# The real half of the SSM output tables: from VectorE to GpSimd and ScalarE

**Profiler page.** The page is one execution under the profiler, slowest core; times in us unless marked ns, Lnnn a source line. Parts: engine busy times, 40 slices in busy tenths (PEclk is TensorE's granted clock), DMA queues, the critical chain, the costliest instruction groups (busy, mean ns, idle before and its releaser), DMA issues.

```text
span 1581.5 us, 29910 instructions; the slowest of 8 cores (1567.6 to 1581.5 us)
## 1 busy us (share of the span) xinstructions
PE 1289.1 (82%) x11094; PEld 706.3 (45%) x11094; DVE 889.4 (56%) x1651; ACT 467.0 (30%) x829; POOL 381.2 (24%) x601
## 2 busy tenths in 40 slices
PE   3658788846555986599669999889999999999994
PEld 2325544534343443255445554445445545544442
DVE  5676377726452577775303589877432243244786
ACT  2337432211211673336534300213202302301321
POOL 5313108786888810000000000000000000001343
PEclk8889999878776997799879999999999999999998
DMA  9734542477864311063484335002302202203112
GB/s 181 174 74 136 152 141 85 138 261 213 270 185 159 66 39 41 20 173 130 144 222 129 54 133 147 1 27 50 58 0 54 51 4 54 54 1 67 67 67 80
DMA packets 58586, 162.13 MB, mean 103 GB/s; under 512 B 14687, under 2 KB 31423, under 8 KB 50093
## 3 DMA queue, kind: packets, MB, share of 16 engines
q1 hardware_dynamic: 44061, 100.02, 19.6%
q0 software_dynamic: 6320, 41.44, 14.2%
q10 hardware_dynamic: 8064, 18.77, 3.6%
HBM read 159.86 MB, written 38.72 MB: 126 GB/s over the span
## 4 chain that ended last, share of the span: by engine, by line
PE 51%; DVE 17%; POOL 10%; issue 9%; DMA 6%; ACT 3%; SPq 2%; DVEq 1%; ACTq 0%; POOLq 0%
PE PS L1185 19%; PE PS L1203 15%; PE PS L1194 6%; PE PS L1383 4%; POOL XH L1008 2%; POOL XH L1007 2%; POOL SCR L1005 2%; DMA XJ<-usc 2%; POOL SCR L1006 2%; PE PS L1217 2%; DVE LN L2006 1%; DMA W<-wall 1%; DMA WSL<-winsc 1%; DVE R L2170 1%; DVE LNA L1990 1%
## 5 line engine op out<-in xcount | busy, mean ns | idle before, releaser
L1203 PE MATMUL PS<-WSL,H 128*128 128x512 bf16 x1088 | 241.5, 379 | 9.6 <-DVE H L2128 9.6
L999 POOL DMA_DIRECT2D WSL<-wall x26 | 14.3, 550 | 822.0 <-PE PS L1203 314.8
L1441 ACT ACTIVATE H<-PS,VECS 128x432 bf16<-128x432 f32 (+1 forms) x160 | 98.1, 621 | 314.8 <-PE PS L1185 314.8
L1203 PEld LDWEIGHTS PS<-WSL,H 128*128 128x128 bf16 x1088 | 106.0, 98 | 138.9 <-issue 11.6
L1194 PE MATMUL PS<-XB,WSL 128*128 128x440 bf16 (+1 forms) x800 | 156.7, 352 | 11.9 <-DMA W<-wall 7.3
L2202 DVE TENSOR_TENSOR R<-PS,R 128x512 f32<-128x512 f32 x136 | 93.9, 691 | 124.9 <-PE PS L1203 124.9
L2128 DVE TENSOR_TENSOR H<-H 128x432 bf16<-128x432 bf16 (+1 forms) x160 | 69.4, 444 | 131.3 <-ACT H L1441 130.9
L1185 PE MATMUL PS<-X,WSL 128*128 128x432 bf16 (+1 forms) x640 | 126.7, 361 | 5.6 <-DVE X L2184 5.6
L1185 PE MATMUL PS<-X,WS 128*128 128x432 bf16 (+1 forms) x640 | 119.8, 347 | 0.4 <-DVE R L2202 0.4
L1194 PEld LDWEIGHTS PS<-XB,WSL 128*128 128x128 bf16 x800 | 76.7, 97 | 84.9 <-issue 16.2
L1194 PE MATMUL PS<-XB,W 128*128 128x440 bf16 (+1 forms) x480 | 105.4, 374 | 9.1 <-DVE GL L1913 9.1
(11 more groups left out here) (217 smaller groups left out, 2073.6 us busy)
## 6 DMA issues: line engine op xcount, KB each, us to landing
WSL<-wall POOLq DMA_DIRECT2D x26, 1024.0 KB, 10.1
X<-gsc ACTq DMA_DIRECT2D x24, 523.0 KB, 7.7
WSL<-winsc SPq DMA_DIRECT2D x12, 1024.0 KB, 7.2
WA<-winsc SPq DMA_DIRECT2D x8, 1024.0 KB, 6.2
XS<-xp SPq DMA_DIRECT2D x15, 512.0 KB, 9.9
R<-xp SPq DMA_DIRECT2D x15, 512.0 KB, 5.5
yp<-R SPq DMA_DIRECT2D x15, 512.0 KB, 2.6
WS<-wall POOLq DMA_DIRECT2D x5, 1024.0 KB, 8.5
```

What stands on the lines that cost most here:

```text
L1203: ins = MM(PS[:, b, :], lhsT=cols(act, 128 * r, 128)[:, kc, :], rhs=wm[:, kc, :], start=(kc == 0 and bias is None), stop=(kc == 7))
L1441: return ACT.activation(out=out, in_=in_, func=func, bias=bias, scale=scale)
```

**Timings so far.**

| | us |
|---|---|
| runs | 1722.57, 1592.68, 1583.16 (median 1592.68) |
| profiled execution | 1582.58 |
| its span, slowest core (core 0) | 1581.5 |
| spans of the others | 1567.6 to 1577.8 |
| busy: TensorE, VectorE, ScalarE, GpSimd | 1289.1, 889.4, 467.0, 381.2 |

**Computes.**

```
abar       = exp(dt * (a_re + i*a_im))                 # per group and state
h[l]       = abar * h[l-1] + bbar * u[l]               # complex scan over the tokens
y[l]       = Re(C h[l]) + D * u[l]
za         = gelu(y) * sigmoid(gelu(y) @ w_glu + b_glu)
branch A   = za @ w_a_out
branch B   = silu(layer_norm(causal_depthwise_conv31(glu(x)))) @ w_b_out + b
mix        = (sigmoid(gate_a) * A + sigmoid(gate_b) * B) @ w_o + b_o
x          = LN1(alpha * x + mix);  x = LN2(alpha * x + relu(x @ w1 + b1)^2 @ w2 + b2)
```

**Patch.** The real half leaves VectorE. A new function `pre_c` in GpSimd's program makes it, in sixteen blocks of 128x256, two to a part: two multiplies and an add in place. The two result buffers alternate, `SCR[:, 0]` and `OST`. They are free at this time: `SCR` held the scan's products, `OST` is used again by the state outputs in `SO`. A block's buffer is free again when ScalarE has copied the block two before it (`A_PADC`). ScalarE's `pre_c` copies a block to its columns of `CSE` in two instructions of 64x256 and signals `A_PADC`; it stands at the places of `PRE_C_DVE`, the same as VectorE's. VectorE keeps the imaginary half. TensorE and `cs_store` wait for both.

In GpSimd's queue parts 0 and 1 come ahead of the weight load `cast("s0", ("in", 6))` and parts 2 to 7 behind it. Nine semaphores of the set-up are merged into two (`D_SET`, `G_SET`) that count in the order in which they were signalled before, to free two for the new signals.

```diff
-    D_ID, D_ZR, D_FR, D_BB, D_AR = sig("d_id", 1), sig("d_zr", 1), sig("d_fr", 1), sig("d_bb", 1), sig("d_ar", 1)
+    D_SET, G_SET = sig("d_set", 5), sig("g_set", 4)
...
+    G_PRC, A_PADC = sig("g_prc", 16), sig("a_padc", 16)
...
+    def prc_buffer(n):
+
+        return (SCR[:, 0, :] if n % 2 == 0 else OST[:].rearrange("p a b -> p (a b)")).rearrange("p (e q c) -> p e q c", e=8, q=2)
...
         def cs_store(e8):
-            SP.wait_ge(*D_PRC.at(0, 2 * e8 + 1))
+            SP.wait_ge(*D_PRC.at(0, e8))
+            SP.wait_ge(*A_PADC.at(0, 2 * e8 + 1))
...
+        def pre_c(e8):
+
+            for n in (2 * e8, 2 * e8 + 1):
+                t, tb = prc_buffer(n), SCR[:, 1, :].rearrange("p (e q c) -> p e q c", e=8, q=2)
+                if n >= 2:
+                    POOL.wait_ge(*A_PADC.at(0, n - 2))
+                POOL.tensor_tensor(out=t, in0=x_b(CRE, 2 * n, 2), in1=pw_b(0, 1, 2 * n, False, 2), op=ALU.mult)
+                step(POOL.tensor_tensor(out=tb, in0=x_b(CIM, 2 * n, 2), in1=pw_b(1, 1, 2 * n, False, 2), op=ALU.mult))
+                POOL.tensor_tensor(out=t, in0=t, in1=tb, op=ALU.add).then_inc(*G_PRC.inc(0, n))
+                POOL.wait_ge(*G_PRC.at(0, n))
...
+        POOL.wait_ge(*D_BBP.at(1))
+        pre_c(0)
+        pre_c(1)
         cast("s0", ("in", 6), P_BO.at(0, 19))
+        for e8 in range(2, 8):
+            pre_c(e8)
...
-            PE.wait_ge(*D_PRC.at(0, 2 * e8 + 1))
+            PE.wait_ge(*D_PRC.at(0, e8))
+            PE.wait_ge(*A_PADC.at(0, 2 * e8 + 1))
...
         def pre_c(stage, k):
+            if (stage, k) in PRE_C_DVE:
+                e8 = PRE_C_DVE[stage, k]
+                if e8 >= 2:
+                    ACT.wait_ge(*P_PC.at(0, e8 - 2))
+                    ACT.wait_ge(*AT["cs", e8 - 2])
+                elif e8 == 0:
+                    ACT.wait_ge(*D_BBP.at(1))
+                for n in (2 * e8, 2 * e8 + 1):
+                    ACT.wait_ge(*G_PRC.at(0, n))
+                    dst = CSE[:, e8 % 2][:, 2 * (n % 2):2 * (n % 2) + 2, :, 0, :].rearrange("p q t (g c) -> p t q g c", g=2)
+                    for gm in range(2):
+                        sl = slice(64 * gm, 64 * gm + 64)
+                        ins = act(dst[sl, :, :, gm, :], prc_buffer(n)[sl], AF.Copy)
+                    ins.then_inc(*A_PADC.inc(0, n))
...
-                for ri in range(2):
-                    TTm(out=UA[:], in0=x_b(CRE, 4 * e8), in1=pw_b(ri, 1, 4 * e8, False), op=ALU.mult)
-                    tt(UB[:], x_b(CIM, 4 * e8), pw_b(1 - ri, 1, 4 * e8, False), ALU.mult)
-                    dst = CSE[:, e8 % 2][:, :, :, ri, :].rearrange("p q t (g c) -> p t q g c", g=2)
+                TTm(out=UA[:], in0=x_b(CRE, 4 * e8), in1=pw_b(1, 1, 4 * e8, False), op=ALU.mult)
+                tt(UB[:], x_b(CIM, 4 * e8), pw_b(0, 1, 4 * e8, False), ALU.mult)
+                dst = CSE[:, e8 % 2][:, :, :, 1, :].rearrange("p q t (g c) -> p t q g c", g=2)
```

More of the change, by code:

```diff
@@ L646, in build @@
     D_RUN = sig("d_run")
-    D_ID, D_ZR, D_FR, D_BB, D_AR = sig("d_id", 1), sig("d_zr", 1), sig("d_fr", 1), sig("d_bb", 1), sig("d_ar", 1)
-    D_PRB, D_PRC, D_BBP, D_K0 = sig("d_prb"), sig("d_prc", 16), sig("d_bbp", 1), sig("d_k0", 16)
-    G_ONES, G_ZERO, G_DT, G_MAG, G_PRB = sig("g_ones", 1), sig("g_zero", 1), sig("g_dt", 1), sig("g_mag", 1), sig("g_prb")
+    D_SET, G_SET = sig("d_set", 5), sig("g_set", 4)
+    S_ID, S_ZR, S_FR, S_BB, S_AR = range(5)
+    S_ONES, S_ZERO, S_DT, S_MAG = range(4)
+    D_PRB, D_PRC, D_BBP, D_K0 = sig("d_prb"), sig("d_prc"), sig("d_bbp", 1), sig("d_k0", 16)
+    G_PRB = sig("g_prb")
+    G_PRC, A_PADC = sig("g_prc", 16), sig("a_padc", 16)
     G_CWT, G_SCAN, D_RES, D_R1, G_Y = sig("g_cwt", 2), sig("g_scan", 2), sig("d_res", 1), sig("d_r1", 1), sig("g_y", 1)
@@ L705, in x4, with pw_b, x_b @@
         return view(X4, base, [(2092, 4), (1, 2092)]), view(X4, base + 8368, [(621, 4), (1, 621)])
-    def pw_b(ri, lo, q0, rev):
-        ap = PW[:, lo:lo + 8, ri, q0:q0 + 4]
+    def pw_b(ri, lo, q0, rev, nq=4):
+        ap = PW[:, lo:lo + 8, ri, q0:q0 + nq]
         if rev:
             ap = ap[:, ::-1, :]
-        return ap.unsqueeze(3).broadcast_to([128, 8, 4, 16])
-    def x_b(t, q0):
-        return t[:, q0:q0 + 4, :].unsqueeze(1).broadcast_to([128, 8, 4, 16])
+        return ap.unsqueeze(3).broadcast_to([128, 8, nq, 16])
+    def x_b(t, q0, nq=4):
+        return t[:, q0:q0 + nq, :].unsqueeze(1).broadcast_to([128, 8, nq, 16])
     def runs(t, h):
@@ L1058, in pool_program @@
         POOL.wait_ge(*AT["vec"])
-        POOL.tensor_tensor(out=DT, in0=T3, in1=ldt, op=ALU.pow).then_inc(*G_DT.inc(0))
-        POOL.wait_ge(*D_ID.at(0))
+        POOL.tensor_tensor(out=DT, in0=T3, in1=ldt, op=ALU.pow).then_inc(*G_SET.inc(0, S_DT))
+        POOL.wait_ge(*D_SET.at(0, S_ID))
         taps(0)
         cast("s0", ("in", 0), AT["x", 7])
-        POOL.wait_ge(*D_ZR.at(0))
-        POOL.tensor_tensor(out=MAG, in0=T3, in1=ZR, op=ALU.pow).then_inc(*G_MAG.inc(0))
+        POOL.wait_ge(*D_SET.at(0, S_ZR))
+        POOL.tensor_tensor(out=MAG, in0=T3, in1=ZR, op=ALU.pow).then_inc(*G_SET.inc(0, S_MAG))
         taps(1)
         cast("s1", ("in", 1))
-        POOL.wait_ge(*D_BB.at(0))
+        POOL.wait_ge(*D_SET.at(0, S_BB))
         for e8 in range(8):
@@ L1743, in pre_angle @@
         def pre_angle():
-            DVE.wait_ge(*G_DT.at(0))
+            DVE.wait_ge(*G_SET.at(0, S_DT))
             DVE.wait_ge(*AT["vec"])
             tt(ZR, are, DT, ALU.mult)
-            TTm(out=TH, in0=aim, in1=DT, op=ALU.mult).then_inc(*D_ZR.inc(0))
-            DVE.wait_ge(*D_ZR.at(0))
+            TTm(out=TH, in0=aim, in1=DT, op=ALU.mult).then_inc(*D_SET.inc(0, S_ZR))
+            DVE.wait_ge(*D_SET.at(0, S_ZR))
             ts(GS, TH, 1.0 / (2.0 * math.pi), ALU.mult)
@@ L1826, in pre_bb @@
             tt(TBf, BRE[:], bq(FI), ALU.mult)
-            TTm(out=BBI[:], in0=TAf, in1=TBf, op=ALU.add).then_inc(*D_BB.inc(0))
-            DVE.wait_ge(*D_BB.at(0))
+            TTm(out=BBI[:], in0=TAf, in1=TBf, op=ALU.add).then_inc(*D_SET.inc(0, S_BB))
+            DVE.wait_ge(*D_SET.at(0, S_BB))
         def prod(ta, tb, xr, xi, lo, q0, rev, part, last):
@@ L1872, in pre_c @@
                     DVE.wait_ge(*AT["cs", e8 - 2])
-                for ri in range(2):
-                    TTm(out=UA[:], in0=x_b(CRE, 4 * e8), in1=pw_b(ri, 1, 4 * e8, False), op=ALU.mult)
-                    tt(UB[:], x_b(CIM, 4 * e8), pw_b(1 - ri, 1, 4 * e8, False), ALU.mult)
-                    dst = CSE[:, e8 % 2][:, :, :, ri, :].rearrange("p q t (g c) -> p t q g c", g=2)
[L1877 to L1882, removed]
+                TTm(out=UA[:], in0=x_b(CRE, 4 * e8), in1=pw_b(1, 1, 4 * e8, False), op=ALU.mult)
+                tt(UB[:], x_b(CIM, 4 * e8), pw_b(0, 1, 4 * e8, False), ALU.mult)
+                dst = CSE[:, e8 % 2][:, :, :, 1, :].rearrange("p q t (g c) -> p t q g c", g=2)
+                for gm in range(2):
+                    sl = slice(64 * gm, 64 * gm + 64)
+                    ins = TTm(out=dst[sl, :, :, gm, :], in0=UB[sl], in1=UA[sl], op=ALU.subtract)
+                ins.then_inc(*D_PRC.inc(0, e8))
+                DVE.wait_ge(*D_PRC.at(0, e8))
             if (stage, k) in PRE_C_PE:
```

26 lines of the change are left out of this document (13 added, 13 removed).

**Predicted.** Around part 0 the chain of waits runs on VectorE while TensorE stands still. From a base of 1583.2 us, -2.80 + 0.55 + 0.43 + 0 = -1.82 gave 1581.3 us, range 1574 to 1596.

**Outcome.** The edit hardly moved the run time (-0.29%).

The change took **1583.51 us** (median of 20 runs) against 1589.37 us for the kernel before (20 runs, the three shown at the start among them). The ratio of the two is 0.9971, with a 95% interval of 0.9957 to 0.9984. That is 4.6 us less, 2.5 to 6.8. The forecast was 1.8 us less. The sign and the main mechanism held; the size lies outside the interval.

A forecast was written before the change was run, and what follows sets the result against it.

The forecast's parts named there:

- The real half of part 0: VectorE's first half of part 0, 642.66 to 645.46 us, leaves the chain of waits: -2.80 us.
- Squares beside GpSimd: Tile 4's last two squares on VectorE run longer beside GpSimd's first blocks: +0.55 us, ends 0 and 0.86.
- Imaginary half beside block 2: At part 0, GpSimd's block 2 partly meets one VectorE subtract of four instructions: +0.43 us, ends 0 and 3.44.
- The norm stage together: From VectorE's sign flip of C to TensorE's start of `BO` 16: part 0's three terms, -1.82 us.
- Part 7: At part 7 TensorE's 2.81 us wait passes from VectorE to ScalarE's copies, 0.40 us each; nothing saved: 0 us.
- Parts 1 to 6: These parts lie beside matmuls and TensorE never waits for them, so moving their halves gives 0 us.
- The sum: Whole kernel: -2.80 + 0.55 + 0.43 + 0 = -1.82 us, all else unchanged; forecast chance 0.45.
- The path gets the whole half: At part 0 GpSimd and VectorE miss each other and copies are short: -3.1 us, 1580.1 us; chance 0.2.
- Given back in `SO`: TensorE comes 2 us earlier but `SO`'s transfers do not, so the gain ends there: 1583.2 us; chance 0.2.
- GpSimd sits on all of the imaginary half: At part 0 all four VectorE instructions cost 0.86 us more, the squares 0.86: +1.5, 1584.7 us; chance 0.1.
- It does not do what it says: GpSimd or ScalarE is late at part 0, so tables or silus wait for blocks: 1583.2 us; chance 0.05.
- What would show it: Profile signs: `BO` 16 idle near 16 us, four copies per part behind two silus, GpSimd +37 us, VectorE -23.

The follow-up runs named there:

- e3: The change, but GpSimd's first block waits for the norm's sums and its third for VectorE's table: 1578.56 us, ratio 0.9975 to the kernel before.
- e1: The change with only part 0's real half on GpSimd and ScalarE, parts 1 to 7 whole on VectorE: 1579.55 us, ratio 0.9981 to the kernel before.
- e2: The change with part 0 whole on VectorE, only the real halves of parts 1 to 7 moved: 1581.63 us, ratio 0.9985 to the kernel before.
- e9: The change with nothing moved: semaphores merged, both halves of all parts on VectorE; 1586.13 us against 1585.01 before, ratio 1.000.
- e8: The change with ScalarE making part 7's copies three times, waiting for itself after each pair: 1584.30 us, ratio 1.001 to the kernel before.
- e6: The change with part 7 made four steps earlier on VectorE and ScalarE: 1579.93 us, ratio 0.998 to the kernel before.

**Why the prediction was right or wrong.**

- **The real half of part 0, -2.80.** It came: between the norm's second slice (`LN`) and the next piece there are 3.95 us where there were 6.50, on the mean of the cores. That is 2.55 less, 2.80 minus most of what the remaining half got longer.
- **Squares beside GpSimd, +0.55.** Met as forecast, slightly less: 0.44 us on the two rows, 0.24 on the mean of the cores in the time up to the norm's reciprocal (7.79 to 8.03); e3 brings back all of it. That the size came out near is in part luck. The eight squares of 516.13, read as beside an idle GpSimd, ran beside small instructions of it (128x32), and the eight of 567.47, with none beside them, took 2.46 us. Taken from these the term is (5.13 - 2.46) / 8 x 2 = 0.67. The row in the kernel before:

```profile
567.47 2.46 DVE L1982 TENSOR_TENSOR G<-CVN 128x440 bf16<-128x440 bf16 x8
```

- **Imaginary half beside block 2, +0.43.** Measured 0.33, in the second subtract: one of four instructions, as foreseen. The half that was taken was a guess; what came is what was left of GpSimd's multiply, less 0.15. Block 2 was expected 1.80 us after VectorE's first multiply began (644.4 against 642.6) and began 1.91 after it (646.60 against 644.69).
- **The norm stage together.** -2.30 us where -1.82 was forecast. This is the bulk of the sum, and e3 (0.58 us for both meetings) and e1 (0.38 for block 2's) confirm its two additions.
- **Part 7, 0.** The change of owner was right, and the copy of 0.40 us measured 0.42. The size was off by 0.3: the stage went from 5.55 to 5.85. Four copies 0.02 longer are 0.08 of it, and from the last copy's end to TensorE's start it is 0.47 us where the forecast used 0.24, a silu's. This step is mis-sized by those two. The stage itself scatters by 0.2 us between executions.
- **Parts 1 to 6, 0.** TensorE's waits show it right. All its groups between 672 and 763 us have 0.0 in the last column, before and now. Three of the changed kernel's four:

```profile
L1219 PE MATMUL PS<-XB,WSL 128*128 128x440 bf16 (+1 forms) x314 | 59.1, 347 | 0.0
L1210 PE MATMUL PS<-CVN,WSL 128*128 128x440 bf16 (+1 forms) x140 | 26.4, 348 | 0.0
L1201 PE MATMUL PS<-CSE,BBP 128*32 128x224 bf16 x192 | 6.7, 256 | 0.0
```

  Over all eight parts VectorE's multiply into `UB` takes 793 ns on the mean where it took 684, and the subtract 792 instead of 686. The excess lies in parts 0, 1 and 2; from part 3 on the two engines don't meet. Nobody waits for parts 1 and 2. GpSimd does its waiting here, most of it for ScalarE (between 628 and 780 us):

```profile
L1062 POOL TENSOR_TENSOR SCR<-BBR,PW 128x256 f32<-128x256 f32 x8 | 6.0, 755 | 99.5 <-ACT CSE L1465 69.9 <-DVE CP L1903 29.6
```

- **The sum, -1.82.** This is the step that failed. The local terms give -2.00, the runs -4.6 and -4.9. The sum took everything outside part 0 and part 7 as unchanged. It was not: the part behind `SO` was 1.5 to 1.7 us shorter, at a higher granted clock. e2, whose two stages on the path measured as before and which moves only parts 1 to 7, got 2.4 us by its ratio and 1.7 ± 1.3 by the mean of the cores. The remaining microsecond is not placed; single executions scatter by that much. So it is shown that the gain is larger than the path gives. e9's merging gives no sign of being the reason. That the clock makes the difference fits one profiled execution of each kernel and the clocks on record of all executions, but it is not shown: nothing here sets the clock by itself, and why moving parts 1 to 7 should raise it is open.
- **The rivals.** "The path gets the whole half" is out: e3 shows the meetings. Without them the stage is at -2.88, the -2.80 of the whole half. "Given back in `SO`" is out: e8's 4 us came through, and the mean of the cores has all that the stages give, and more. "GpSimd sits on all of the imaginary half" is out: one subtract of four instructions was met. Where the two engines do start together, at parts 1 and 2, three of the four are met and cost 1.1 us, not 3.44. "It does not do what it says" is out: GpSimd's second block is done by 635.3, and ScalarE comes for it at 646.48.
- **What would show it.** VectorE -19.6 us instead of -23, since the meetings of parts 0 to 2 take some of it back; GpSimd +34.9 instead of 37; four copies to a part, behind two silus, hold. The idle time at `BO` 16 was called near 16 and is 13.72; 1.64 us of the difference are the slower matmuls ahead of it.
- **The base.** The forecast time, 1581.3, is 2.2 us from the measured 1583.51, but two misses cancel in it. The base taken from three runs, 1583.2, was 6.2 below the median of twenty; the gain was too small, by 2.8 by the ratio and by 4.0 by the two medians. A gain of 1.8 us is a ratio of 0.9989, outside the measured interval.

**What to carry to other kernels.**

Before work is moved to another engine to get it off the path, look whether its place is what puts it there: in the norm stage, putting the whole table behind the norm gave 5.9 us with 2.0 paid back, the other engine 2.3, and both together 5.6 with nothing paid back there. One changed number in a table of places was worth about as much as the new engine, whose ratio it can't be told from. Where two engines make the halves of one table, look for the last part at what the slower one still has in its queue: 4 us of copies added to ScalarE at part 7 were 4 us at TensorE. And when the stages that a change touches explain only half of a repeated difference, compare the mean span of all cores, and the granted clock of the untouched stages, before inventing a wait.

**What the runs showed of the hardware.**

- Instructions of VectorE with two SBUF inputs and GpSimd's beside them lengthen each other, by less than a whole instruction each: 0.44 us for two squares, 0.33 for a subtract, 0.44 for GpSimd's multiply of 0.63. The one that began later gets longer by what was left of the other, less about 0.15 us, in all 14 meetings of parts 1 and 2 on the core that was read.
- The same 32 matmuls behind the same gaps took 8.93 or 6.00 us, by the granted clock, in two kernels whose instructions there are the same.
- The stage between part 7 and the end of `SO` took 65 to 68 us from core to core in the profiled execution of before, 61 to 71 in e1's and 65 to 74 in e6's, which is a wider spread than anything that this change moves. Only the stages ahead of it, the ratios and the mean of the cores can carry a verdict of a microsecond.
